# Transition into the FFN rebuilt, and key weights queued earlier, in a hybrid attention and recurrence layer on 8 cores

### What does this kernel compute?

```python
h = rmsnorm(x, norm1) * (1 + scale1) + shift1              # scale, shift, gate: silu(cond) @ ada_w + ada_b, per group
merged = sigmoid(za) * attention(h) + sigmoid(zr) * rec    # rec = rmsnorm(o_f + o_b, r_gain) * silu(rg), 8 heads
x = x + gate1 * (merged @ w_o)
h = rmsnorm(x, norm2) * (1 + scale2) + shift2
u = h @ w_up                                               # 1024 -> 5632, then a 3-tap convolution along the tokens
x = x + gate2 * ((silu(a) * b) @ w_down)                   # a, b = halves of the convolved u
y = rmsnorm(x, final_norm)
```

### What does the change do?

Two parts. In the first phase the two key units stand behind the fourth modulation unit in the list instead of behind the eighth; ScalarE rounds them before it takes the modulation rows; the second key chunk is multiplied between modulation units. Around the FFN transition: six blocks of rows are begun in the recurrent phase instead of four (two of them in the split ring, which now outlives the mixers), with their matmuls placed between the last head's steps; the last merges are reordered and the root's table is loaded ahead; in the FFN phase squares are kept for all eight blocks and summed behind the seventh block; gain and mask, and shift and mask, are worked out before the root is there, so that one multiply and one add follow it; the first two up units are interleaved; GpSimd has no part left.

```diff
@@ -73,7 +73,7 @@
 A_EARLY = (0, 1, 2, 3, 4, 5, A_CTX)
 NVA = A_PAST + 2
 
-WO_AHEAD = 4
+WO_AHEAD, WO_BANK = 6, (0, 1, 2, 3, 6, 7, 0, 1)
 VW = 256
 
 
@@ -91,7 +91,7 @@
 PARTS = 3
 NROUND = 6
 ada = lambda r, k0=0, k1=KC: [("ada", KC * r + k, "raw") for k in range(k0, k1)]
-UNITS = ada(0) + [("k", b, "split") for b in range(2)] + ada(1) + [("va", j, "split") for j in range(2)]
+UNITS = ada(0, 0, 4) + [("k", b, "split") for b in range(2)] + ada(0, 4) + ada(1) + [("va", j, "split") for j in range(2)]
 END_A = len(UNITS)
 UNITS += [("q", j, "raw") for j in range(KC)]
 END_B = len(UNITS)
@@ -103,7 +103,7 @@
     _own = [(n, _h, "raw") for n in ("back", "rq", "rg", "zr", "za")]
     UNITS += _own[:1] + _v[:1] + _own[1:3] + _v[1:] + _own[3:] + _g if _v else _own[:3] + _g[:2] + _own[3:] + _g[2:]
 END_C = len(UNITS)
-UNITS += [("wo", j, "raw" if j < WO_AHEAD else "ffn") for j in range(KC)] + [("up", j, "ffn") for j in range(2 * FB)]
+UNITS += [("wo", j, "raw" if j < 4 else "split" if j < WO_AHEAD else "ffn") for j in range(KC)] + [("up", j, "ffn") for j in range(2 * FB)]
 DOWN_PARTS = ((0, 8), (8, 16), (16, FB))
 UNITS += [("down", 3 * j + i, "ffn") for j in range(KC) for i in range(3)]
 UNIT_AT = {u[:2]: n for n, u in enumerate(UNITS)}
...
@@ -322,9 +321,9 @@
                 st.wait_used(act, "ada", KC * r + KC - 1)
                 nc.scalar.activation(MR[:, r, :], PS[:, B_ADA + r, 0:2 * P], ACT.Copy).then_inc(mr_ok, 1)
 
-            rows(0)
             for b in range(2):
                 st.round(act, "k", b)
+            rows(0)
 
             def shift(k):
                 act.wait_ge(xn_ok, k + 1)
@@ -339,7 +338,7 @@
                 act.wait_ge(shifted_ctx, k + 1)
                 nc.scalar.activation(HH[:, k, :], X[:, k, :], ACT.Copy).then_inc(rounded, 1)
 
-            for step, x in ((shift, 0), (shift, 1), (high, 0), (shift, 2), (high, 1), (shift, 3), (high, 2), (rows, 1), (high, 3), (shift, 4), (shift, 5),
+            for step, x in ((shift, 0), (shift, 1), (high, 0), (shift, 2), (high, 1), (shift, 3), (high, 2), (high, 3), (rows, 1), (shift, 4), (shift, 5),
                             (high, 4), (shift, 6), (high, 5), (shift, 7), (high, 6), (high, 7)):
                 step(x)
             st.round(act, "va", 0)
@@ -377,9 +376,11 @@
             turn(0)
             columns(1, 0, KC // 2)
             keys(0)
-            columns(1, KC // 2, KC)
+            columns(1, 4, 6)
+            keys(1)
+            columns(1, 6, KC)
             turn(1)
-            for k in range(1, KC):
+            for k in range(2, KC):
                 m = keys(k)
             m.then_inc(st.used["split"], 2)
 
...
@@ -1184,7 +1187,7 @@
 
                 w, _ = st.raw_unit(pe, "wo", j)
                 for k in range(k0, k1):
-                    nc.tensor.matmul(PS[:, j, 0:NO], w[:, k, :], ATT[:, k, :], start=k == 0, stop=False)
+                    nc.tensor.matmul(PS[:, WO_BANK[j], 0:NO], w[:, k, :], ATT[:, k, :], start=k == 0, stop=False)
 
             for h in range(RH):
                 if h:
@@ -1215,20 +1218,24 @@
                     value_tiles(nc, pe, t, st, units, recurrent_tiles(t), lambda i: PS[0:ROWS[i], i % 2, 0:VW], v_done, v_out, h // 2 * NTILE, 2, {})
             h = RH - 1
             pe.wait_ge(merged, RH - 2)
-            for j in range(2):
-                merged_rows(j, 0, RH - 2)
+            merged_rows(0, 0, RH - 2)
             transposes(h)
+            merged_rows(1, 0, RH - 2)
             group_states(h)
             scores(h)
+            pe.wait_ge(sig_ok, 2 * RH)
+            merged_rows(2, 0, RH - 2)
+            pe.wait_ge(rgz_ok, 2 * RH)
+            merged_rows(3, 0, RH - 2)
+            outputs(h)
+            pe.wait_ge(sf_ok, RH)
+            merged_rows(4, 0, 3)
+            squares(h)
+            merged_rows(4, 3, RH - 2)
+            merged_rows(5, 0, RH - 2)
             pe.wait_ge(merged, RH - 1)
-            pe.wait_ge(sig_ok, 2 * RH)
-            pe.wait_ge(rgz_ok, 2 * RH)
-            merged_rows(0, RH - 2, RH - 1)
-            merged_rows(1, RH - 2, RH - 1)
-            merged_rows(2, 0, RH - 1)
-            merged_rows(3, 0, RH - 1)
-            outputs(h)
-            squares(h)
+            for j in range(WO_AHEAD):
+                merged_rows(j, RH - 2, RH - 1)
 
         @block.scalar
         def _(act):
@@ -1302,6 +1309,9 @@
                 gate_units = [("gate", 3 * h + 3 + i) for i in range(3 if h + 1 < RH else 0)]
                 if h:
                     keys(h - 1)
+                if h == RH:
+                    act.wait_ge(sig_ok, 2 * RH)
+                    nc.scalar.activation(ROOT1[:, :], t["ones"][:, 0:1], ACT.Sqrt).then_inc(root1_ok, 1)
                 if h < RH:
                     gates(h)
                 for u in value_units or gate_units[:2]:
@@ -1310,6 +1320,8 @@
                     take_out(h - 1)
                 if h:
                     root(h - 1)
+                if h == RH:
+                    act.wait_ge(root1_ok, 1)
                 if h < RH:
                     sigmoids(h)
                 if value_units:
@@ -1371,10 +1383,12 @@
                 V.tensor_tensor(ATT[:, h, :], ATT[:, h, :], SG[:, 3, :], ALU.mult).then_inc(za_ok, 1)
 
             def merge(h):
+                dve.wait_ge(o_out, 2 * h + 1)
+                dve.wait_ge(rgz_ok, 2 * h + 2)
+                ch.link(V.scalar_tensor_tensor(OR[:, h % 3, :], OR[:, h % 3, :], vec[:, VEC["rgain"]], RGZ[:, h % 3, :], ALU.mult, ALU.mult))
                 dve.wait_ge(root_ok, h + 1)
                 ch.link(V.reciprocal(RT[:, h % 2, :], RT[:, h % 2, :]))
-                ch.link(V.scalar_tensor_tensor(OR[:, h % 3, :], OR[:, h % 3, :], vec[:, VEC["rgain"]], RT[:, h % 2, :], ALU.mult, ALU.mult))
-                ch.link(V.tensor_tensor(OR[:, h % 3, :], OR[:, h % 3, :], RGZ[:, h % 3, :], ALU.mult))
+                ch.link(V.tensor_tensor(OR[:, h % 3, :], OR[:, h % 3, :], RT[:, h % 2, :], ALU.mult))
                 V.tensor_tensor(ATT[:, h, :], ATT[:, h, :], OR[:, h % 3, :], ALU.add).then_inc(merged, 1)
 
             def weights(h):
@@ -1466,27 +1480,30 @@
                     query(h)
                     queries(h)
                     out_gates(h)
-                if h:
+                if h == RH:
+                    merge(h - 2)
+                if h and h != RH - 1:
                     merge(h - 1)
 
 
 def ffn_phase(nc, a, o, t, st, sb, sem):
 
     PS, vec, MOD, A2, ATT = t["PS"], t["vec"], t["MOD"], t["A2"], t["ATT"]
-    X, H2 = t["HO"], sb("h2", [P, KC, NO])
+    X, H2, MM = t["HO"], sb("h2", [P, KC, NO]), sb("shift2_masked", [P, KC, NO])
     OM, x_in = t["OM"], t["x_own_in"]
-    SQ, RS = sb("f_sq", [P, 2, NO]), sb("f_rstd", [P, 2, NO])
+    SQ, RS = sb("f_sq", [P, KC, NO]), sb("f_rstd", [P, 2, NO])
     CA, CB, SA = sb("conv_a", [P, 2, NOUT]), sb("conv_b", [P, 2, NOUT]), sb("silu_a", [P, 2, NOUT])
     G = sb("gated", [P, FB, NOUT])
     Y = sb("y_t", [P, KC, NOUT])
-    B_O, B_SS, B_U = 0, 7, 2
+    B_O, B_SS, B_SX, B_U = 0, 7, 4, 2
+    H2_PARTS = ((0, 1), (1, 2), (2, 3), (3, 4), (4, 6), (6, 8))
     NB = 4
 
     OUT_COND = ((0, 2 * LA - 2, 0), (2 * LA - 2, NOUT, 1))
 
     y_st = sem("y_stored")
-    wo_ok, sq_ok, ss_done, root_ok, rs_ok, h2_ok = sem("resid_ok"), sem("f_sq_ok"), sem("f_ss_done"), sem("f_root_ok"), sem("f_rs_ok"), sem("h2_even_ok")
-    h2_scaled, h2_shifted, h2_odd_ok = sem("h2_odd_scaled"), sem("h2_odd_shifted"), sem("h2_odd_ok")
+    wo_ok, sq_ok, ss_done, root_ok, rs_ok, h2_ok = sem("resid_ok"), sem("f_sq_ok"), sem("f_ss_done"), sem("f_root_ok"), sem("f_rs_ok"), sem("h2_ok")
+    mm_ok, xa_ok = sem("shift2_masked_ok"), sem("h2_gained")
     mid_ok, tap_ok, silu_ok, g_ok = sem("conv_mid_ok"), sem("conv_taps_ok"), sem("silu_ok"), sem("gated_ok")
     y_ok, y_sq, y_ss, y_root, y_rs, y_out = sem("y_ok"), sem("y_sq_ok"), sem("y_ss_done"), sem("y_root_ok"), sem("y_rs_ok"), sem("y_out")
     conv = vec[:, VEC["conv"]].rearrange("p (a b) -> p a b", a=4)
@@ -1495,18 +1512,6 @@
         return PS[:, B_U + i % NB, 0:NO]
 
     with nc.Block() as block:
-        @block.gpsimd
-        def _(pool):
-
-            pool.wait_ge(x_in, 32)
-            pool.wait_ge(wo_ok, KC)
-            pool.wait_ge(rs_ok, 1)
-            for k in range(1, KC, 2):
-                nc.gpsimd.tensor_tensor(H2[:, k, :], X[:, k, :], RS[:, 0, :], ALU.mult).then_inc(h2_scaled, 1)
-            for k in range(1, KC, 2):
-                pool.wait_ge(h2_shifted, k // 2 + 1)
-                nc.gpsimd.tensor_tensor(H2[:, k, :], H2[:, k, :], OM[:, :], ALU.mult).then_inc(h2_odd_ok, 1)
-
         @block.sync
         def _(sp):
             st.load_to(sp, len(UNITS))
@@ -1517,25 +1522,39 @@
 
         @block.tensor
         def _(pe):
-            for j in range(KC):
+            def rows(j):
+
                 if j >= WO_AHEAD:
                     pe.wait_ge(wo_ok, j - WO_AHEAD + 1)
                 w, used = st.raw_unit(pe, "wo", j)
```

(88 more changed lines are left out.)

### Where does the old version spend its time?

How to read it: one execution, slowest core, us unless ns; L and a number is a source line. 1 busy time by engine, 2 the same in 40 slices (tenths; PEclk the granted TensorE clock), 3 DMA queues, 4 the chain that set the end, 5 groups by cost and what they waited for, 6 DMA issues and landing times. The chain is left out here.

```text
span 781.5 us, 14349 instructions; the slowest of 8 cores (773.9 to 781.5 us)
## 1 busy us (share of the span) xinstructions
PE 726.3 (93%) x5971; PEld 663.6 (85%) x5971; DVE 402.3 (51%) x985; ACT 250.5 (32%) x525; POOL 138.1 (18%) x87
## 2 busy tenths in 40 slices
PE   6679799899999999999999999999999779999994
PEld 3249688666679999999999999999998679999993
DVE  1285756555551904894088912987068254444102
ACT  4466332444543122341232412332122232222001
POOL 0070533020101311331231502531200020000000
PEclk9869999999999999999999999999999789999997
DMA  8894272067657503533233422525023598887831
GB/s 261 264 294 151 77 228 63 17 214 243 213 173 179 171 1 118 190 91 109 81 93 134 123 77 83 196 95 162 2 58 120 169 337 254 265 266 248 237 113 31
DMA packets 38001, 121.15 MB, mean 155 GB/s; under 512 B 4512, under 2 KB 9392, under 8 KB 37936
## 3 DMA queue, kind: packets, MB, share of 16 engines
q1 hardware_dynamic: 37648, 119.56, 48.8%
q0 software_dynamic: 288, 0.68, 0.6%
HBM read 118.55 MB, written 1.16 MB: 153 GB/s over the span
## 5 line engine op out<-in xcount | busy, mean ns | idle before, releaser
L176 POOL TENSOR_TENSOR w_lo<-w_to_split,w_hi 128x1024 fp32r<-128x1024 f32 x36 | 102.1, 2850 | 357.9 <-ACT w_hi L169 348.1
L199 PE MATMUL ps<-h_hi,w_hi 128*128 128x352 f32 (+5 forms) x304 | 96.0, 316 | 3.1 <-issue 2.1
L1539 PE MATMUL ps<-h,w_ffn 128*128 128x148 f32 x704 | 91.6, 293 | 3.6 <-DVE h L1608 3.4
L1539 PEld LDWEIGHTS ps<-h,w_ffn 128*128 128x128 f32 x704 | 90.5, 193 | 4.7 <-issue 3.6
L201 PE MATMUL ps<-h_hi,w_lo 128*128 128x352 f32 (+5 forms) x304 | 93.1, 306 | 0.0
L200 PE MATMUL ps<-h_lo,w_hi 128*128 128x352 f32 (+5 forms) x304 | 93.1, 306 | 0.0
L199 PE MATMUL ps<-w_hi,h_hi 128*128 128x256 f32 (+1 forms) x320 | 91.8, 287 | 0.0
L201 PE MATMUL ps<-w_hi,h_lo 128*128 128x256 f32 (+1 forms) x320 | 89.9, 281 | 0.0
L200 PE MATMUL ps<-w_lo,h_hi 128*128 128x256 f32 (+1 forms) x320 | 89.7, 280 | 0.0
L1119 PE MATMUL ps<-h_own,w_raw 128*128 128x148 f32 x640 | 84.7, 290 | 0.0
L1119 PEld LDWEIGHTS ps<-h_own,w_raw 128*128 128x128 f32 x640 | 81.8, 190 | 0.0
(11 more groups left out here) (256 smaller groups left out, 1283.5 us busy)
## 6 DMA issues: line engine op xcount, KB each, us to landing
w_raw<-in_w_ada SPq DMA_DIRECT2D x48, 512.0 KB, 7.7
w_ffn<-in_w_up SPq DMA_DIRECT2D x44, 512.0 KB, 5.7
w_to_split<-in_w_gate SPq DMA_DIRECT2D x24, 512.0 KB, 4.4
w_ffn<-in_w_down SPq DMA_DIRECT2D x16, 512.0 KB, 5.2
x_t<-in_x_t SPq DMA_DIRECT2D x8, 578.0 KB, 10.9
w_raw<-in_w_q SPq DMA_DIRECT2D x8, 512.0 KB, 7.9
w_raw<-in_w_back SPq DMA_DIRECT2D x8, 512.0 KB, 6.5
w_to_split<-in_w_vr SPq DMA_DIRECT2D x8, 512.0 KB, 4.9
```

The costliest lines, as they stand in the source:

```text
L176: self.nc.gpsimd.tensor_tensor(self.lo[:, s % PARTS, :], self.slot(n), self.hi[:, s % PARTS, :].bitcast(F32), ALU.subtract).then_inc(self. ...
L199: nc.tensor.matmul(out, st_hi, mv_hi, start=first, stop=False)
L1539: m = nc.tensor.matmul(up_bank(i), w[:, k, :], H2[:, k, :], start=k == 0, stop=k == KC - 1)
```

### How fast was the old version?

| | before |
|---|---|
| time, median of 3 | 784.3 us |
| profiled execution: its time, span of the slowest core | 783.32 us, 781.5 us |
| TensorE matmul busy, share of the span | 726.3 us, 93% |
| VectorE, ScalarE, GpSimd busy | 402.3, 250.5, 138.1 us |
| granted TensorE clock, mean of the core | 0.969 |
| granted clock at 36 to 53 us, at 611 to 634 us | 0.50, 0.72 |
| DMA share at 20 to 24, 24 to 26, 26 to 28, 28 to 32 us | 1.00, 0.46, 0.25, 1.07 |
| the two scalings L420 at 46.42 us | 0.64 us |
| first up matmul L1539; continuous from | 632.13 us; 633.96 us |

### What did the forecast say?

The prediction took the kernel as bound by TensorE almost everywhere (93% busy). From 784.3 us it subtracted 10.5 for the FFN transition and 2.5 for the start, giving 771.3 us, range 768 to 776.

### What happened to the run time?

Change in run time: -1.2%.

The changed kernel took 0.9878 of the time of the kernel before (95% interval 0.986 to 0.9896), which is 774.7 us against 784.3, or 9.6 us less (774.7 is 784.3 times the ratio; single executions took 774.09 to 775.86 us). Left out of all times here are executions, of either kernel, in which the cores of one die or of both showed a lower clock; those of the changed kernel took 793 to 811 us. The two profiled executions took 783.32 and 775.86 us and are 7.5 us apart, so rows compared between them add up to less than 9.6.

The account below looks back on a forecast made before the run.

Parts of the forecast that it names:

- the transition into the FFN: Between last head and up matmuls: filled gap, shorter chain and faster clock save 9 to 12 us, likeliest 10.5.
- The filled gap and the clock: FFN transition, 606.6 to 611.4 us: about 30 matmuls (some 4 us) fill TensorE's gap, after which the clock was low.
- the forecast of 0.9 us for the table load: Last merge before the FFN: taking the root's 1.28 us table load off the chain saves about 0.9 us in the end.
- Two short steps behind the reciprocal: Chain after the last row block: only two VectorE steps of about 0.3 us remain behind the reciprocal.
- "about 1 us" of wait for the seventh block's weights: FFN phase rows: TensorE waits about 1 us, as that load can only start with the phase.
- "the rows' last matmul near 619": FFN transition: the row blocks' last matmul comes near 619 us, about 1 us of it a wait for weights.
- "in full flow near 624 to 627": Up matmuls: first near 622.5 us, full flow near 624 to 627 by clock, against 633.96 plus some 2 us before.
- The start: First phase: key weights rounded and split earlier, first keys near 46.2 instead of 48.65 us; 2 to 3 us, likeliest 2.5.
- The other side: FFN weights start no sooner, up matmuls wait; early key weights delay modulation units: about 786 us; slower given 0.02.

### Why was the prediction right in sign and range, and 3.4 us too low?

The forecast was 771.3 us, in a range of 768 to 776: 10.5 us from the transition into the FFN and 2.5 us from the first phase. The kernel took 774.7 us. The main cause of the gain of 9.6 us is the transition, where TensorE now works through a gap of 3.66 us and has less left to do behind it. With the first phase as before, that part alone gave 6.5 us (ratio 0.9917); the first phase alone gave 2.1 us (0.9973).

- **The filled gap and the clock: right; the earlier merge brought no earlier start.** The forecast put some 30 row matmuls into the 4 us in which TensorE had waited for the last merge, and the table load off its chain. In the profile 24 matmuls lie beside the last head's output and squares, 12 more behind them for the seventh head, the root needs no load, and the FFN phase starts after a wait of 0.30 us instead of 3.66. The last merge ends 1.0 us sooner (610.05 instead of 611.06 us on core 7), as the forecast of 0.9 us for the table load says. But it no longer sets the start: TensorE's own row matmuls last until 611.52 us. The gain is in what is done by then: 84 row matmuls instead of 56, and a fast clock. Behind the last projection the phase begins 0.3 us sooner on seven cores (20.5 instead of 20.8 us); on core 0, where the granted clock was 0.57 at 602 to 606 us, it begins 1.4 us later. Fewer rows are left in the phase and they run fast: on the unhindered core 5 all of them end 8.6 us after the phase's start, where they took 14.1 to 15.9 us before.
- **Two short steps behind the reciprocal: right.** One multiply and one add of 0.32 us each stand ahead of the first up matmul; from the last row to the first up matmul it takes 3.8 us instead of 4.9. The TensorE clock falls in this pause on seven of the eight cores all the same: 32 up matmuls take 5.94 us on core 7, while the later ones take 0.126 each (84.56 us for 672).
- **The step that failed: "about 1 us" of wait for the seventh block's weights.** The output rows are multiplied in eight blocks, each with its own 512 KB of weights, and the seventh block's were the first that had no buffer ahead of the FFN phase. This load can start only when the FFN phase has its buffers, 1.8 us before TensorE wants it on core 7. Taken in pairs of neighbours (0-1, 2-3, 4-5, 6-7), on the core that came first the weights landed 3.2 to 3.3 us after issue, and TensorE already waited 1.5 to 1.7 us. On the one that came second they landed 4.7 to 5.5 us after issue; TensorE waited 3.0 to 3.8 us instead of 1, and on three of the four the clock fell behind the wait (the next 16 matmuls took 3.28 us on core 7, against 2.25 on core 5). So "the rows' last matmul near 619" became 623.5 us on core 7, and "in full flow near 624 to 627" became a first up matmul at 627.38. The stretch from the phase's first matmul to the last up matmul, 111.8 to 112.5 us before, shrank by 9.2 to 10.5 us on the first cores, as the forecast 9 to 12 says, but by 4.9 to 6.5 us on the second ones, and the slowest core is the kernel's time. With this one load moved into the recurrent phase the stretch fell to 100.5 to 102.6 us on all cores, with a granted clock of 1.00 over the rows: that shows the wait as what was missing in the stretch. The time came to 772.4 us (ratio 0.9848, 0.982 to 0.9875); this interval overlaps that of the change (0.986 to 0.9896), so the times alone do not show the gain of 2.3 us.
- **The start: right in mechanism, over-sized on the slowest core.** The forecast was 2 to 3 us from GpSimd's split of the key weights being out of the way of VectorE's scalings, and ScalarE's first shift 1.2 us sooner. The scalings did fall from 5.12 to 0.99 us, and the hole in the transfers was used (DMA share 0.97 and 1.01 at 24 to 28 us, instead of 0.46 and 0.25). But in the kernel before only two cores had 5.1 to 5.2 us there; five had 3.0 to 3.1 and one 0.99. And on core 7 the first shift came 0.5 us later (41.71 instead of 41.17 us), since the modulation rows came 1.5 us later; of this, 0.9 us came from a later end of the squares in this execution. In the mean of the cores the shift came 1.4 us sooner. First keys came at 47.7 us instead of the forecast 46.2 on core 7; the mean of the cores fell from 48.0 to 46.2, and that of the last key matmul by 1.5 us. Timed alone this part gave 2.1 us (0.9 to 3.3), which holds the forecast too.
- **The other side.** The forecast named as its strongest danger that the weights' stream starts no sooner and TensorE has to wait for it. This happened for one row block on each core and not for the up units, and took back a part of the gain, not all of it.

The Trainium skill, HBM Reference, section Specifications, says that two cores share a memory domain's bandwidth, about 425 GB/s alone and 358 each when both stream. In this case's trace core 0, the first of its pair, moved 391 and 403 GB/s at 612 to 614 and 614 to 616 us, and 262 to 342 GB/s in the windows of 2 us from 618 to 630 us, so the trace agrees in direction. But shares of bandwidth would lengthen a transfer, and in the changed kernel most of the delay lay ahead of it, as the last section shows.

### What carries over to other kernels?

When a compute gap is closed ahead of a phase boundary, the next thing the engine needs can be a load that the boundary itself holds back, as here: list what is wanted in the phase's first microseconds and give it a buffer on the near side, be it one unit. Read such a load's latency on every core, not on one, since the slowest sets the time and its neighbour's queue may be what makes it slow. Compare an early stage between two kernels over all cores, and from an event that the change cannot reach: here one core alone would have blamed 1.5 us of delay on the key units moved in front, where 0.9 us of it was there already and the mean of the eight cores shows none.

### What did the runs show of the hardware?

The late landing is mostly a late start, not a slow transfer. In the changed kernel the cores 0, 3, 5 and 6 moved the first packet of the seventh block's weights 0.92 to 1.03 us after the issue; cores 1, 2, 4 and 7 only 2.18 to 2.79 us after it. The first 512 KB then took 1.5 to 1.8 us, against 1.5 to 1.7 on the others, and the landing was reported 0.7 to 1.3 us after that, against 0.6 to 0.8. Windows of 1 us of the changed kernel show it, first core 5 (issue at 606.22), then core 7 (issue at 611.79); the last two columns are the DMA share and GB/s:

```profile
606.00:607.00 1.00, 0.76 (x6) 0.79 (x7) 0.16 (x1) 0.00 (x0) 0.00 (x0) 1.00 0.00 0
607.00:608.00 1.00, 0.99 (x8) 0.77 (x7) 1.00 (x6) 0.55 (x2) 0.00 (x0) 1.00 0.68 233
...
612.00:613.00 1.00, 1.00 (x9) 1.00 (x9) 0.59 (x3) 0.06 (x1) 0.00 (x0) 1.00 0.00 0
613.00:614.00 1.00, 0.56 (x5) 0.34 (x3) 1.00 (x6) 0.84 (x3) 0.00 (x0) 1.00 0.00 0
614.00:615.00 1.00, 0.00 (x0) 0.00 (x0) 1.00 (x6) 0.77 (x4) 0.00 (x0) 1.00 0.62 242
```

With the neighbour's twelve up loads held back, one second core started at 0.96 us like a first one; three others, whose neighbour had issued its own two units 0.5 to 1.3 us before, started at 1.5 to 2.1 us. The traces of all six kernels bear the pattern out: the first row unit that each core loads in the FFN phase had its first packet after 0.92 to 1.05 us on all 24 cores that came first in their pair, and after 1.3 to 2.8 us on 21 of the 24 that came second. The other three are the core just named and two of the kernel before, which came 6.7 and 6.9 us after their neighbours: they started at 1.08 and 1.18 us, but their first 512 KB took 2.5 and 2.6 us, so there the transfer was the slow part. What in the chip makes the first packet wait was not found; the traces of two cores have no common clock, so the order within a pair is by each core's own time.

GpSimd's two splits and three VectorE multiplies with two operands in SBUF hinder each other. In the kernel before the multiplies ran by themselves:

```profile
29.85 3.91 DVE L403 TENSOR_TENSOR x_t<-x_t,rstd 128x1156 f32<-128x1156 f32 x3 [24.06 <-ACT rstd L319]
```

Beside the splits these 3.91 us became 8.23, and the splits took 6.01 us instead of 4.67. One by one the multiplies took 1.36, 3.52 and 3.51 us and the splits 2.58 and 3.47, where 1.36 and 2.35 is the time of one that is not held up: each waited for the one under way to end, and then ran at its own pace. The Trainium skill, SBUF — State Buffer, section Who interferes with whom, states that a VectorE instruction with two inputs in SBUF contends with a GpSimd instruction that reads SBUF. The trace agrees.

Output stores took longer where the two cores of a pair ended close together. The down matmuls ended at 753.4 to 763.3 us in the changed kernel and at 755.8 to 758.2 us in the one with the seventh block's weights moved; from there to the end it took 9.4 to 11.1 us in the first and 12.2 to 14.3 us in the second. DMA issues of core 4 (count, size, median us to landing), in the changed kernel:

```profile
out_y<-y_t SPq DMA_DIRECT2D x8, 73.0 KB, 2.1
```

and in the other:

```profile
out_y<-y_t SPq DMA_DIRECT2D x8, 73.0 KB, 3.8
```

The six traces have 24 pairs of cores. In the six pairs whose down matmuls ended within 1.4 us of each other, by each core's own time, 12.2 to 14.3 us followed on both cores; in the fifteen that ended 3.6 us or more apart, 9.4 to 11.6 us. Both kinds stand in one execution: with the first phase alone changed, cores 0 and 1 ended their down matmuls 0.2 us apart and needed 13.8 us more, cores 6 and 7 4.5 us apart and needed 9.8 and 9.9. That is a pattern in the traces; no run was made to set the distance and nothing else.
